# The Fourier group's position transform on inputs folded about the middle of the sequence

**Profiler page.** One profiled execution on the slowest core, in us unless ns is written; L12 is line 12 of the kernel. 1 busy time (PEld: TensorE's weight loads), 2 busy tenths in 40 slices (PEclk: granted clock), 3 DMA queues, 4 the chain that ended last, 5 costly groups with the idle time before them and its releaser, 6 DMA issues.

```text
span 1577.3 us, 17701 instructions
## 1 busy us (share of the span) xinstructions
PE 1452.0 (92%) x6313; PEld 593.1 (38%) x6314; DVE 317.0 (20%) x802; ACT 277.4 (18%) x479; POOL 158.5 (10%) x275
## 2 busy tenths in 40 slices
PE   5999989897899998799999999999988889999896
PEld 2444436445433333333333333333334333333332
DVE  2110015235311111011111111111110111111016
ACT  2261126511111111011111111101100101111010
POOL 0000030030111011001110111111100010110100
PEclk9999989997799999899999999999998999999998
DMA  9905740135479999999983999999999995899967
GB/s 385 376 1 213 256 160 4 50 151 220 160 280 397 386 394 394 394 397 346 396 325 134 394 394 397 396 395 394 392 394 392 393 392 226 304 395 393 394 252 269
DMA packets 194702, 488.37 MB, mean 310 GB/s; under 512 B 8774, under 2 KB 9478, under 8 KB 191386
## 3 DMA queue, kind: packets, MB, share of 16 engines
q1 hardware_dynamic: 186768, 467.19, 78.4%
q0 software_dynamic: 7440, 20.72, 3.5%
q10 hardware_dynamic: 474, 0.19, 0.1%
HBM read 473.37 MB, written 20.46 MB: 313 GB/s over the span
## 4 chain that ended last, share of the span: by engine, by line
PE 59%; DMA 34%; DVE 3%; ACT 2%; issue 1%; POOL 1%; SPq 0%; POOLq 0%; DVEq 0%; ACTq 0%
PE bank L709 24%; DMA WA<-w 16%; DMA WB<-w 15%; PE bank L730 12%; PE bank L519 7%; PE bank L631 3%; DMA WB<-w_in 2%; PE bank L552 2%; PE bank L603 1%; PE bank L479 1%; POOL WB L1194 1%; PE bank L592 1%; PE bank L705 1%; PE bank L692 1%; PE bank L727 1%
## 5 line engine op out<-in xcount | busy, mean ns | idle before, releaser
L709 PE MATMUL bank<-WA,WORK 128*64 128x512 f32 x1536 | 354.5, 613 | 0.0
L709 PE MATMUL bank<-WB,WORK 128*64 128x512 f32 x1408 | 318.7, 603 | 0.0
L709 PEld LDWEIGHTS bank<-WA,WORK 128*64 128x64 f32 x1536 | 133.5, 141 | 199.0 <-issue 176.5
L709 PEld LDWEIGHTS bank<-WB,WORK 128*64 128x64 f32 x1408 | 119.2, 139 | 179.7 <-issue 159.1
L730 PE MATMUL bank<-WA,WORK 128*64 128x512 f32 x768 | 175.4, 598 | 0.9
L1144 DVE TENSOR_SCALAR WORK<-bank 128x256 f32<-128x256 f32 x92 | 39.1, 425 | 626.6 <-PE bank L709 626.6
L730 PE MATMUL bank<-WB,WORK 128*64 128x512 f32 x704 | 160.8, 598 | 0.8
L892 ACT ACTIVATE WORK<-WORK 128x256 f32<-128x256 f32 x92 | 37.9, 412 | 514.2 <-DVE WORK L1144 514.2
L894 ACT ACTIVATE WORK<-bank 128x256 f32<-128x256 f32 x92 | 35.3, 383 | 445.3 <-PE bank L716 339.4
L519 PE MATMUL bank<-WB 128*128 128x512 f32 x256 | 111.4, 592 | 1.7 <-DMA WB<-w_in 1.7
L705 PE MATMUL bank<-WORK 96*64 96x512 bf16 x184 | 44.3, 394 | 54.1 <-DMA WA<-w 31.9
(11 more groups left out here) (217 smaller groups left out, 912.9 us busy)
## 6 DMA issues: line engine op xcount, KB each, us to landing
WA<-w SPq DMA_DIRECT2D x64, 2048.0 KB, 14.4
WB<-w SPq DMA_DIRECT2D x64, 2048.0 KB, 14.5
WA<-w SPq DMA_DIRECT2D x64, 1024.0 KB, 8.6
WB<-w SPq DMA_DIRECT2D x64, 1024.0 KB, 9.2
WA<-w_ada SPq DMA_DIRECT2D x12, 2048.0 KB, 19.6
WA<-y_dram SPq DMA_DIRECT2D x8, 1024.0 KB, 12.7
WB<-w_in SPq DMA_DIRECT2D x1, 4096.0 KB, 36.4
WB<-w_in SPq DMA_DIRECT2D x2, 2048.0 KB, 32.6
```

The lines of the kernel that those rows point to most:

```text
L709: last = pe.matmul(bank[part][64 * half:64 * half + 64, :], xgT[:, k % 4, (k // 4) * 64:(k // 4) * 64 + 64], w1[:, 8 * n + k, :], start=Fa ...
```

**Old kernel.**

- time, median of 3 runs: 1579.59 us (1579.26 to 1580.93)
- span of the profiled execution: 1577.3 us
- TensorE matmul, busy: 1452.0 us (92%)
- VectorE, busy: 317.0 us (20%)
- ScalarE, busy: 277.4 us (18%)
- GpSimd, busy: 158.5 us (10%)
- chain that ended last: PE 59%, DMA 34%, DVE 3%, ACT 2%
- position matmuls (L552) in that chain: 2%
- moved by DMA: 488.37 MB, mean 310 GB/s

**Reference program.**

```python
def fourier_mix(u, w_f):
    B, S, _ = u.shape
    ug = u.reshape(B, S, N_FOURIER_GROUPS, FOURIER_GROUP).astype(jnp.float32)
    f = jnp.fft.fftn(ug, axes=(1, 3), norm="ortho").real
    y = jnp.einsum("bsgc,gcd->bsgd", f.astype(u.dtype), w_f)
    return y.reshape(B, S, FOURIER_WIDTH)
...
        h = modulate(rmsnorm(x, g_mix[l]), sh_a, sc_a)
        proj = h @ w_in[l]
...
        y_f = fourier_mix(u_f, w_fourier[l])
        y_d = diff_attention(q, k, v, rel_bias, lam, lam_init, g_subln[l])
        mix = jnp.concatenate([y_f, y_d], axis=-1) @ w_out[l]
        x = x + gt_a[:, None, :] * mix
        h = modulate(rmsnorm(x, g_ffn[l]), sh_f, sc_f)
        y = moe(h, w_router[l], b_router[l], w1[l], b1[l], w2[l], b2[l])
```

**Patch.** The position matrices are symmetric (cosine) and antisymmetric (sine) about position 256. So the inputs `uT` (channels by positions) are folded first on VectorE: `uf` holds position 0 and the sums `u[s] + u[512-s]` for s = 1 to 255 in its first half, and in its second half a zero column and the differences `u[s] - u[512-s]`. The sums meet only the cosine half of `cw`, the differences only the sine half, 128 columns each. Position 256 has no partner: it is copied to column 0 of `umid`, whose other 127 columns are zero, and its cosine product is added into chunk 2, in the row of the zero column; row 256 of the table is its cosine row. So `fa` has 4 chunks instead of 8, and the table `const_dft` is 512 x 512 instead of 2 x 512 x 512. The channel transform is 16 matmuls of 128 columns and four more for `umid`, one bank to a chunk; the position transform is 16 matmuls of 512 columns and waits for the chunks one by one. The fold stands on VectorE between the second and the third conditioning step, with a wait for the last inputs (`vu_ok`).

```diff
--- before.py
+++ after.py
@@ -115,8 +115,10 @@
         w_in = k3(WB[:, 8192:24576], COLS)
         toep = k3(WB[:, 4096:4096 + HEADS * TW], TW)
         chan = WB[:, 7680:7936]
-        fa = WB[:, 17408:21504].rearrange("p (s g c d) -> p s g c d", s=NT, g=GROUPS, c=2)
-        dft = WB[:, 8192:12288].rearrange("p (c s n) -> p c s n", c=2, s=NT)
+        fa = WB[:, 17408:19456].rearrange("p (s g d) -> p s g d", s=NT, g=GROUPS)
+        uf = k3(WB[:, 19456:21504], S)
+        umid = k3(WB[:, 10240:10752], P)
+        dft = k3(WB[:, 8192:10240], S)
         gate_row = WB[:, 8192:9216]
         scale_row = WB[:, 9216:10240]
         shift_row = WB[:, 10240:11264]
@@ -240,6 +242,7 @@
         prob_tr = sem("prob_tr")
         pv_mm = sem("pv_mm")
         oss_mm = sem("oss_mm")
+        fold_ok = sem("fold_ok")
         fa_mm = sem("fa_mm")
         fy_mm = sem("fy_mm")
         row_mm = sem("row_mm")
@@ -370,7 +373,7 @@
             sp.dma_start(wf.rearrange("p (g d) -> p g d", g=GROUPS), A["w_fourier"].rearrange("l g c d -> c (l g) d"))\
                 .then_inc(in_wf, 16)
             sp.dma_start(chan, A["const_chan"]).then_inc(in_wf, 16)
-            sp.dma_start(dft, A["const_dft"].rearrange("c (s p) n -> p c s n", p=P)).then_inc(in_dft, 16)
+            sp.dma_start(dft, A["const_dft"].rearrange("(s p) n -> p s n", p=P)).then_inc(in_dft, 16)
             sp.wait_ge(skew_out, 16)
 
             row = HEADS * (REL + 1)
@@ -533,24 +536,23 @@
             last.then_inc(cw_mm, 1)
 
             pe.wait_ge(cw_ok, 1)
-            for i in range(8):
-                st, gp = i // 2, i % 2
-                if i >= 4:
-                    pe.wait_ge(fa_v if i % 2 else fa_a, (i - 4) // 2 + 1)
-                for g in range(2 * gp, 2 * gp + 2):
-                    last = pe.matmul(bank[i % 4][:, (g % 2) * 256:(g % 2) * 256 + 256],
-                                     uT[:, g, st * P:(st + 1) * P], cw[:, g, :, :], start=True, stop=True)
+            pe.wait_ge(fold_ok, 1)
+            for c in range(NT):
+                for g in range(GROUPS):
+                    last = pe.matmul(bank[c][:, g * P:(g + 1) * P], uf[:, g, c * P:(c + 1) * P], cw[:, g, c // 2, :],
+                                     start=True, stop=(c != 2))
+                    if c == 2:
+                        last = pe.matmul(bank[c][:, g * P:(g + 1) * P], umid[:, g, :], cw[:, g, 0, :],
+                                         start=False, stop=True)
                 last.then_inc(fa_mm, 1)
-            pe.wait_ge(fa_a, 4)
-            pe.wait_ge(fa_v, 4)
             pe.wait_ge(in_dft, 16)
             for g in range(GROUPS):
                 if g >= 2:
                     pe.wait_ge(fy_ok, g - 1)
-                for c in range(2):
-                    for s in range(NT):
-                        last = pe.matmul(bank[4 + g % 2][:, :], fa[:, s, g, c, :], dft[:, c, s, :],
-                                         start=(c == 0 and s == 0), stop=(c == 1 and s == NT - 1))
+                for c in range(NT):
+                    pe.wait_ge(fa_v if c % 2 else fa_a, c // 2 + 1)
+                    last = pe.matmul(bank[4 + g % 2][:, :], fa[:, c, g, :], dft[:, c, :],
+                                     start=(c == 0), stop=(c == NT - 1))
                 last.then_inc(fy_mm, 1)
 
 
@@ -825,10 +827,9 @@
             for c in range(2):
                 last = act.activation(cw[:, :, c, :], bank[c][:, :].rearrange("p (g d) -> p g d", g=GROUPS), ACT.Copy)
             last.then_inc(cw_ok, 1)
-            for i in range(0, 8, 2):
+            for i in range(0, NT, 2):
                 act.wait_ge(fa_mm, i + 1)
-                act.activation(fa[:, i // 2, 0:2, :, :].rearrange("p g c d -> p (g c d)"), bank[i % 4][:, :], ACT.Copy)\
-                    .then_inc(fa_a, 1)
+                act.activation(fa[:, i, :, :].rearrange("p g d -> p (g d)"), bank[i][:, :], ACT.Copy).then_inc(fa_a, 1)
             for g in range(GROUPS):
                 act.wait_ge(fy_mm, g + 1)
                 act.activation(mixT[:, g, :], bank[4 + g % 2][:, :], ACT.Copy).then_inc(fy_ok, 1)
@@ -979,11 +980,20 @@
                 if g >= 2:
                     qk_norm(g - 2)
             add_mod(1)
+            half = S // 2
+            dve.wait_ge(vu_ok, 8)
+            dve.wait_ge(proj_mm, 16)
+            dve.memset(uf[:, :, half:half + 1], 0.0)
+            dve.memset(umid[:, :, 1:P], 0.0)
+            dve.tensor_copy(umid[:, :, 0:1], uT[:, :, half:half + 1])
+            dve.tensor_copy(uf[:, :, 0:1], uT[:, :, 0:1])
+            dve.tensor_tensor(uf[:, :, 1:half], uT[:, :, 1:half], uT[:, :, S - 1:half:-1], ALU.add)
+            dve.tensor_tensor(uf[:, :, half + 1:S], uT[:, :, 1:half], uT[:, :, S - 1:half:-1], ALU.subtract)\
+                .then_inc(fold_ok, 1)
             add_mod(2)
-            for i in range(1, 8, 2):
+            for i in range(1, NT, 2):
                 dve.wait_ge(fa_mm, i + 1)
-                dve.tensor_copy(fa[:, i // 2, 2:4, :, :].rearrange("p g c d -> p (g c d)"), bank[i % 4][:, :])\
-                    .then_inc(fa_v, 1)
+                dve.tensor_copy(fa[:, i, :, :].rearrange("p g d -> p (g d)"), bank[i][:, :]).then_inc(fa_v, 1)
 
             def output_norm(h):
                 dve.wait_ge(o_root, h + 1)
@@ -1297,7 +1307,9 @@
     s = np.arange(S)
     ang = 2 * np.pi * (np.outer(s, s) % S) / S
     norm = 1 / math.sqrt(S * DV)
-    dft = np.stack([np.cos(ang) * norm, -np.sin(ang) * norm]).astype(f)
+    half = S // 2
+    dft = np.concatenate([np.cos(ang[0:half]), np.cos(ang[half:half + 1]), -np.sin(ang[1:half])]).astype(f)
+    dft = (dft * norm).astype(f)
 
     rel = np.arange(REL) - (S - 1)
     nb = NBUCKET // 2
```

**Effect.** New time over old: 0.9892, so faster.

| | before | after |
|---|---|---|
| time, median | 1580.26 us (4 runs, 1579.26 to 1581.42) | 1561.19 us (4 runs, 1560.71 to 1566.15) |
| ratio of the times | | 0.9892, 95% interval 0.9869 to 0.9915 |
| span of the profiled execution | 1577.3 us | 1559.7 us |
| TensorE matmul, busy | 1452.0 us | 1432.8 us |
| VectorE, busy | 317.0 us | 318.3 us |

The kernel became 19.1 us faster by the medians and 17.6 us faster by the profiled spans. The interval allows 13 to 21 us, so the traces tell the terms apart better than the medians do. Both kernels scatter by several us from run to run: one of the four runs after took 1566.15 us, and 13 further runs of the kernel before lay between 1576.67 and 1584.38 us, with a median of 1579.60 us.

What follows compares the result with a forecast made beforehand. TensorE was taken as the bound where the change acts. Savings of 13.9 + 2.7 + 0.8 = 17.4 us, less up to 1 us for clock and transfer noise, gave 1562.6 us, range 1559.5 to 1567.0.

Steps and rivals of the forecast that it cites:

- The position transform: Position matmuls on TensorE: 32 of 64 records left at 0.433 us each, so 13.9 us instead of 27.72.
- The channel transform: Channel matmuls on TensorE: 40 records of 128 columns instead of 32 of 256, 4.5 us instead of 7.17.
- The gap: TensorE's 0.83 us idle between channel and position matmuls should close, position matmuls on chunks 0 to 2 covering the last eviction.
- The sum: Saving on TensorE from position matmuls, channel matmuls and closed idle time together: 13.9 + 2.7 + 0.8 = 17.4 us.
- The fold: About six added VectorE operations, about 3.5 us, fitting VectorE's idle time between 167.98 and 174.41 us.
- The reversed reads: Rival on VectorE: backward reads make two folds over 10 us each, TensorE held about 20 us, about 1583 us; slower 0.02.
- The table: Load of the position matrices, halved to 1 MB: there long before 183 us, since 2 MB landed 11.2 us after issue.
- The way to the end: Behind the Fourier group all follows TensorE's progress: shift arrives nearly whole, less up to 1 us for clock and transfer noise.

**Why the prediction was right.**

**Main cause.** The change took 32 of 64 matmul records out of the position transform at a place where TensorE sets the pace, and these 14 us reach the end: with the position matmuls issued twice again and all else as in the changed kernel, the time was 1575.74 us against 1561.19 with the change and 1579.60 without it. The other 3.2 us of the 17.2 us at this place come from a shorter channel transform (2.4 us) and a closed gap ahead of the position transform (0.8 us).

**The position transform.** It was put at 13.9 us instead of 27.72, by 0.433 us for each record. It took 13.75 us in the chain, a record of 512 columns 0.43 us.

**The channel transform.** The prediction put 40 records of 128 columns at 0.1125 us each, taken from the transposes of the attention part: 4.5 instead of 7.17 us. From the first channel record to the first position record it was 4.74 us (178.77 to 183.51), 0.119 us a record. Four added products for position 256 and twice the weight loads per column did not eat the halving of the columns: 40 x 128 columns are 5,120 instead of 32 x 256, 8,192, a ratio of 0.63, and the times have 0.66. The term was mis-sized by 0.2 us. The granted clock was 1.00 in this stretch in both kernels, so it has no part in the 2.4 us, which the traces show and no run tests alone.

**The gap.** The 0.83 us between the two transforms were expected to close, because the first three chunks cover the last eviction. They closed; in one run with all four chunks awaited ahead of the first position matmul the idle piece of 0.83 us came back.

**The sum.** 17.4 us were expected in front of the scores; the last position matmul came 17.2 us earlier (GpSimd's diagonals start at 197.45 instead of 214.63 us).

**The fold.** The prediction put it at about 3.5 us, inside VectorE's idle time before the conditioning copy. It took 2.9 us, and the copy then still waited 3.43 us for TensorE. Its estimate scaled up 0.75 us for 512 elements; 1,020 elements took 1.22 us, less than twice as much. With eight more summing operations, 10 us in all, the stretch from the fold to the copy grew by 6.7 us: the fold was free because it fitted, and 3.4 us more would have fitted. The time grew by 9.2 us; in the traced run the remainder was a lower granted clock in stages that the edit didn't touch.

**The reversed reads.** The strongest way to a slower kernel was that reads with a step of -1 would be many times slower than forward ones. They weren't: 1,020 elements per partition, one operand read backwards, took 1.22 and 1.21 us, and a forward operation on 1,024 elements elsewhere in the kernel took 1.225 us on average. The price put on this way was too high in itself: two folds of 10 us each would first have used up the 6.4 us of idle time, which leaves about 14 us of delay and a kernel of some 1577 us, an estimate from these rows, and not about 20 us and 1583 us. The Trainium skill's "Vector Engine (DVE) Microarchitecture Reference", in "Measured stream behaviour on trn2", gives built-in operations of one or two sources, measured on 32-bit integers, 1.0417 ns per column plus about 75 ns. By this an estimate for 1,020 elements is 1.14 us; the trace has 1.22 with the backward operand, 0.08 us above it.

**The table.** The halved load was expected to be off the path, and it is: with 2 MB moved again the time was 1561.3 us against 1561.19.

**The way to the end.** The shift was expected to arrive nearly whole. The spans differ by 17.6 us, and TensorE's waits on the experts' weights add up to 54.0 us before and 53.9 after. Between them the lead went from 17.2 to 19.2 us and back to 17.5 by TensorE's clock alone: a modulation row ran at a granted clock of 0.54 before (3.69 us) and 1.00 after (2.00 us), the next one took 3.80 and 3.47 us, and one tile of router matmuls at 0.99 before (1.97 us) and 0.50 after (3.62 us). The two levels are 2.4 and 1.2 GHz, and in both kernels TensorE had just been waiting for another engine, whichever level followed. The Trainium skill's "TensorE: Matmul & The Clock Gate", under "What's actually happening", has the low level as the default, from which activity releases the engine; the trace agrees on the two levels, 0.50 and 1.00, and why a stage got the one or the other isn't shown here. The prediction allowed 1 us against the shift for that; in the profiled pair it was 0.3 us in favour. The measured 19.1 us between the medians lie 2 us above the predicted 17.0 us, which the interval of the ratio (13 to 21 us) does not separate.

**What to carry to other kernels.**

Where one engine sets the pace for a stretch and everything behind it hangs on that engine's progress, the records removed there, times their measured duration, are the gain; take the duration from records of the same shape elsewhere in the same trace. Algebra that halves a contraction (symmetry of the matrix, here) costs elementwise work on another engine, so look up that engine's idle time in front of the stage: 2.9 us of folding in a gap of 6.4 us cost nothing, and 13 us cost 6.7. The smaller table brought nothing here, since nobody had waited for its landing.

**What the runs showed of the hardware.**

- A VectorE operation with one float32 operand read backwards along the free dimension costs what a forward one costs: 1.21 to 1.22 us for 1,020 elements per partition, 1.225 us for 1,024 forward.
- Float32 matmul records on 128 x 128 weights take nearly half the time for half the columns, down to 128 columns: 0.43 us at 512 columns, 0.224 us at 256 (7.17 us for 32), 0.119 us at 128 (4.74 us for 40), although each has its own weight load.
- The same stage, untouched by any edit, ran at the one or the other level of TensorE's clock in different kernels: four records in 3.69 us at 0.54 or 2.00 us at 1.00, sixteen in 1.97 us at 0.99 or 3.62 us at 0.50. Between the kernel before and the one after, these differences were 2.0 us one way and 1.7 us the other, and almost cancelled; why they fell as they did isn't shown.
